# The last expert block adds its rows to the other table, one table is loaded while the last blocks run, and GpSimd makes three of the eight final additions

**Profile.** The page is one execution under the profiler, slowest core; times in us unless marked ns, Lnnn a source line. Parts: engine busy times, 40 slices in busy tenths (PEclk is TensorE's granted clock), DMA queues, the critical chain, the costliest instruction groups (busy, mean ns, idle before and its releaser), DMA issues.

```text
span 2171.7 us, 36325 instructions
## 1 busy us (share of the span) xinstructions
PE 1988.6 (92%) x9592; PEld 1487.5 (68%) x9592; DVE 1574.7 (73%) x2206; ACT 1351.4 (62%) x1952; POOL 942.6 (43%) x869
## 2 busy tenths in 40 slices
PE   4899998888988899989889999999999999999993
PEld 2676666555656566676548888888877888888881
DVE  3752374685556655465539999999988999999985
ACT  2421121555656556423338998999878999899982
POOL 1000011661135410044435666666656666666663
PEclk8999998799999999999999999999999999999997
DMA  7464346732122121397249998889999977789957
GB/s 266 140 181 141 98 145 160 218 80 42 40 50 41 40 78 30 113 192 155 80 129 320 327 368 285 244 259 330 354 333 351 343 234 229 217 233 366 287 147 260
DMA packets 162652, 429.18 MB, mean 198 GB/s; under 512 B 26993, under 2 KB 82033, under 8 KB 137889
## 3 DMA queue, kind: packets, MB, share of 16 engines
q1 hardware_dynamic: 92818, 294.36, 38.0%
q0 software_dynamic: 60048, 116.89, 24.2%
q10 hardware_dynamic: 9712, 16.99, 2.7%
HBM read 360.83 MB, written 96.26 MB: 210 GB/s over the span
## 4 chain that ended last, share of the span: by engine, by line
PE 43%; DMA 7%; DVE 3%; issue 2%; ACT 2%; ACTq 1%; POOL 0%; SPq 0%; DVEq 0%; POOLq 0%
PE ps_d L2099 11%; PE ps_r L2082 7%; PE ps_r L2084 7%; PE ps_r L2083 7%; DMA w_experts<-in_w_exp_down 5%; PE ps_y L2072 3%; PE ps_y L2001 2%; PE ps_g L2020 2%; PE ps_d L2039 1%; DMA x_in<-in_tokens 1%; PE ps_g L2106 1%; ACT w_gate_up_high L1612 1%; ACTq L1321 1%; DVE w_gate_up_low L1844 1%; PE ps_d L2001 1%
## 5 line engine op out<-in xcount | busy, mean ns | idle before, releaser
L1844 DVE TENSOR_TENSOR w_gate_up_low<-w_experts,w_gate_up_high 128x1024 fp32r<-128x1024 f32 x416 | 489.3, 1217 | 20.1 <-ACT w_gate_up_high L1612 20.0
L1612 ACT ACTIVATE w_gate_up_high<-w_experts 128x1024 fp32r x416 | 416.6, 1050 | 38.0 <-SPq L1366 17.4
L2082 PE MATMUL ps_r<-w_gate_up_high,gatheredT_high 128*128 128x512 f32 x832 | 335.2, 403 | 5.5 <-DVE gatheredT_low L1850 5.4
L1501 POOL DMA_INDIRECT y_scratch<-e_y,e_target_index x104 | 281.4, 2705 | 108.5 <-POOL e_target_index L1497 93.0
L2084 PE MATMUL ps_r<-w_gate_up_high,gatheredT_low 128*128 128x512 f32 x832 | 326.1, 392 | 0.0
L2083 PE MATMUL ps_r<-w_gate_up_low,gatheredT_high 128*128 128x512 f32 x832 | 324.2, 390 | 0.0
L975 DVE TENSOR_REDUCE neg_max<-ps_scores 128x1 f32<-128x1280 f32 x128 | 190.2, 1490 | 182.5 <-PE ps_scores L1070 182.4
L1879 DVE TENSOR_TENSOR w_down_low<-w_experts,w_down_high 128x2048 fp32r<-128x2048 f32 x103 | 236.0, 2292 | 44.8 <-ACT w_down_high L1637 44.1
L1487 POOL DMA_INDIRECT gathered<-h_scratch,e_gather_index x106 | 197.2, 1860 | 95.2 <-POOL e_gather_index L1484 90.1
L1637 ACT ACTIVATE w_down_high<-w_experts 128x2048 fp32r x103 | 198.0, 1923 | 36.1 <-issue 36.1
L933 ACT ACTIVATE probs<-ps_scores,neg_max 128x1280 f32<-128x1280 f32 x96 | 127.5, 1329 | 102.1 <-DVE neg_max L975 102.0
(11 more groups left out here) (294 smaller groups left out, 3824.1 us busy)
## 6 DMA issues: line engine op xcount, KB each, us to landing
w_experts<-in_w_exp_gate SPq DMA_DIRECT2D x64, 1024.0 KB, 9.4
w_experts<-in_w_exp_up SPq DMA_DIRECT2D x64, 1024.0 KB, 13.0
w_experts<-in_w_exp_down SPq DMA_DIRECT2D x64, 1024.0 KB, 17.3
w_mod_later<-in_w_mod ACTq DMA_DIRECT2D x32, 512.0 KB, 3.7
w_mod_first<-in_w_mod SPq DMA_DIRECT2D x4, 2048.0 KB, 15.4
w_in_raw<-in_w_in SPq DMA_DIRECT2D x32, 256.0 KB, 3.6
values<-in_tokens SPq DMA_DIRECT2D x10, 512.0 KB, 11.3
k_high_low<-k_scratch POOLq DMA_DIRECT2D x8, 640.0 KB, 7.2
```

Of the source, the lines that this page charges most:

```text
L1501: pool.indirect_dma_start(y_d[u], bass.IndirectOffsetOnAxis(ap=si[u][:, 0:1], axis=0), ye[u][:], None, bounds_check=SEQ + P - 1, compute_o ...
L1612: act.activation(split_slice(eH, j), raw_slice(ring, slot, j), ACT.Copy).then_inc(X["wH"], 1)
L1844: nc.vector.tensor_tensor(split_slice(eL, j), raw_slice(ring, slot, j), split_slice(eH, j).bitcast(F32), ALU.subtract).then_inc(X["wL"], 1)
L2082: nc.tensor.matmul(psR[:], xH[:, k], eH[:, k], start=(k == 0), stop=False)
```

**Timings so far.**

| what | value |
|---|---|
| median of 3 runs | 2174.56 us (2169.73 to 2176.85) |
| profiled execution, first to last instruction (the only time that it has) | 2171.7 us |
| TensorE busy in it | 1988.6 us, 92% |
| VectorE busy | 1574.7 us, 73% |
| GpSimd busy | 942.6 us, 43% |
| mean granted TensorE clock | 0.971 |

**Computes.**

```python
def run_block(args):                       # a block: up to 256 rows here, 128 in the kernel
    tok, wt, e = args
    y = swiglu(h_pad[tok], w_eg[e], w_eu[e], w_ed[e])
    return y * wt[:, None]
...
routed = segment_sum(y_blocks, tok_buf)    # each token's 8 expert rows are added up
y = routed + swiglu(h, w_sg, w_su, w_sd)   # and the shared expert's row
...
x = x + gt2 * rmsnorm(y, g_post_ffn[l])    # the layer's output, 1024 x 1024
```

**Modification.** Three things change together.

1. The last block (`last == 2`, odd) adds its rows to the even table `y_d[0]`. So that it is not in flight with the scatter of the block before it, which goes to the same table, GpSimd first waits for that one too.
2. The odd table is thereby complete one block earlier. `ended` is first counted up in the last block's body, behind the wait for the odd scatter two blocks back, and SyncE then loads all of the odd table (four transfers of 1 MB). The even table is loaded when the last scatter has landed: tiles 0 and 1 alone, then three pairs. The two tables change places in memory. TensorE puts the odd rows of tiles 1, 3, 5 into PSUM first, all three, and adds the even rows later.
3. The residual addition of tiles 1, 3, 5 moves from VectorE to GpSimd, behind GpSimd's two tiny instructions of the next tile. The stores of these tiles wait for it.

```diff
-        yB = b.at("y_tiles_last", [P, 2, D], F32, 92 * K)
-        yA = b.at("y_tiles", [P, 6, D], F32, 104 * K)
-        yo = b.at("y_tiles_odd", [P, NT, D], F32, 128 * K)
+        yo = b.at("y_tiles_odd", [P, NT, D], F32, 92 * K)
+        ya = b.at("y_tiles", [P, NT, D], F32, 128 * K)
...
+        ADDED_BY_POOL = (1, 3, 5)
...
             sp.wait_ge(X["ended"], 1)
-            sp.dma_start(yA[:, 0:2], rows_of(y_d[0], 0, 2)).then_inc(s_even[0][0], 16)
+            for h in range(4):
+                sp.dma_start(yo[:, 2 * h:2 * h + 2], rows_of(y_d[1], 2 * h, 2)).then_inc(s_odd[h][0], 16)
             sp.wait_ge(X["ended"], 2)
             for t in range(2):
-                sp.dma_start(yo[:, t:t + 1], rows_of(y_d[1], t, 1)).then_inc(s_odd[t][0], 16)
+                sp.dma_start(ya[:, t:t + 1], rows_of(y_d[0], t, 1)).then_inc(s_even[t][0], 16)
             for h in range(1, 4):
-                sp.dma_start(yA[:, 2 * h:2 * h + 2] if h < 3 else yB[:], rows_of(y_d[0], 2 * h, 2)).then_inc(s_even[h][0], 16)
-                sp.dma_start(yo[:, 2 * h:2 * h + 2], rows_of(y_d[1], 2 * h, 2)).then_inc(s_odd[h + 1][0], 16)
+                sp.dma_start(ya[:, 2 * h:2 * h + 2], rows_of(y_d[0], 2 * h, 2)).then_inc(s_even[h + 1][0], 16)
             for t in range(NT):
-                sp.wait_ge(s_out, t + 1)
+                if t in ADDED_BY_POOL:
+                    sp.wait_ge(S["pool"], 3 * NT + 2 + ADDED_BY_POOL.index(t) + 1)
+                else:
+                    sp.wait_ge(s_out, sum(1 for v in range(t + 1) if v not in ADDED_BY_POOL))
                 sp.dma_start(out[0, t * P:(t + 1) * P, :], y_tile(t)).then_inc(s_st, 16)
...
                 pool.wait_ge(s_scat[u], i * 16 + 16)
-                pool.sem_inc(X["carry"], 1)
+                pool.sem_inc(X["ended" if last == 2 else "carry"], 1)
...
                 pool.wait_ge(X["y"], n * 2 + 4)
+                if last == 2:
+                    pool.wait_ge(s_scat[0], i * 16 + 32)
                 pool.sem_inc(X["carry"], 1)
-                pool.indirect_dma_start(y_d[u], bass.IndirectOffsetOnAxis(ap=si[u][:, 0:1], axis=0), ye[u][:], None,
+                pool.indirect_dma_start(y_d[0 if last == 2 else u], bass.IndirectOffsetOnAxis(ap=si[u][:, 0:1], axis=0), ye[u][:], None,
...
-            for u in range(2):
-                pool.wait_ge(s_scat[u], count * 16 + 32)
-                pool.sem_inc(X["ended"], 1)
+            pool.wait_ge(s_scat[1], count * 16 + 32)
+            pool.sem_inc(X["ended"], 1)
...
+                if t - 1 in ADDED_BY_POOL:
+                    pool.wait_ge(s_z, ADDED_BY_POOL.index(t - 1) + 1)
+                    nc.gpsimd.tensor_tensor(y_tile(t - 1), y_tile(t - 1), x1_tile(t - 1), ALU.add).then_inc(S["pool"], 1)
...
-                step(nc.vector.scalar_tensor_tensor(y_tile(t), y_sum(t), fm[:, 2, t:t + 1], g2[:], ALU.mult, ALU.mult))
-                nc.vector.tensor_tensor(y_tile(t), y_tile(t), x1_tile(t), ALU.add).then_inc(s_out, 1)
+                scaled = nc.vector.scalar_tensor_tensor(y_tile(t), y_sum(t), fm[:, 2, t:t + 1], g2[:], ALU.mult, ALU.mult)
+                if t in ADDED_BY_POOL:
+                    scaled.then_inc(s_z, 1)
+                else:
+                    step(scaled)
+                    nc.vector.tensor_tensor(y_tile(t), y_tile(t), x1_tile(t), ALU.add).then_inc(s_out, 1)
```

More of the change, by code:

```diff
@@ L1266, in tail @@
             "xT", "xH", "xL", "wH", "wL", "wused", "gu", "silu", "act", "aTp", "aH", "dh", "dl",
-            "dn", "y", "weight", "rows", "target", "landed", "carry", "zeroed", "ended")}
+            "dn", "y", "weight", "rows", "target", "landed", "carry", "ended")}
         s_scat = [b.sem(ph, f"e_scattered{u}") for u in range(2)]
@@ L1272, in tail @@
         s_sumP = b.sem(ph, "f_sum_on_pe")
-        s_y1 = b.sem(ph, "f_odd_tile_loaded")
+        s_z = b.sem(ph, "f_scaled_for_pool")
+        s_y1 = b.sem(ph, "f_second_tile_loaded")
         s_sq = b.sem(ph, "f_sq")
@@ L1282, in tail @@
         used = [(E - u + WS - 1) // WS * 48 for u in range(WS)]
-        s_even = [(s_w[1], used[1]), (s_x1s, NT * 16), (s_h2s, NT * 16), (s_cst, 32)]
-        s_odd = [(s_o, NT * 16), (s_y1, 0), (s_xr, NT * 16), (s_w[2], used[2]), (s_w[3], used[3])]
+        s_odd = [(s_w[1], used[1]), (s_x1s, NT * 16), (s_h2s, NT * 16), (s_cst, 32)]
+        s_even = [(s_o, NT * 16), (s_y1, 0), (s_xr, NT * 16), (s_w[2], used[2]), (s_w[3], used[3])]
         PAIRS = SEQ * TOPK // P // 2
         ON_PE = {1: psT, 3: psY, 5: psD}
+        ADDED_BY_POOL = (1, 3, 5)
         turns = [("o", 0, 0), ("o", 0, 1)]
@@ L1333, in y_tile @@
         def y_tile(t):
-            return yA[:, t] if t < 6 else yB[:, t - 6]
+            return ya[:, t]
         def y_sum(t):
@@ L1339, in wait_even @@
         def wait_even(eng, t):
-            sem, at = s_even[t // 2]
+            sem, at = s_even[t if t < 2 else t // 2 + 1]
             eng.wait_ge(sem, at + 16)
         def wait_odd(eng, t):
-            sem, at = s_odd[t if t < 2 else t // 2 + 1]
+            sem, at = s_odd[t // 2]
             eng.wait_ge(sem, at + 16)
@@ L1512, in _ @@
                     for what in xg:
-                        nc.gpsimd.memset(what[:], 0.0).then_inc(X["zeroed"], 1)
+                        nc.gpsimd.memset(what[:], 0.0).then_inc(S["pool"], 1)
                 if t >= 2:
@@ L1521, in _ @@
             index(1, 1)
-            pool.wait_ge(X["zeroed"], 2)
+            pool.wait_ge(S["pool"], 3 * NT + 2)
             pool.wait_ge(s_h2s, NT * 16)
@@ L2156, in joined, with odd_part @@
                 wait_even(pe, t)
+                for h in range(2):
+                    mm = nc.tensor.matmul(ON_PE[t][:, h], ident[:], y_tile(t)[:, h * 512:(h + 1) * 512], start=False, stop=True)
+                mm.then_inc(s_sumP, 1)
+            def odd_part(t):
+                wait_odd(pe, t)
                 if t == 3:
@@ L2160, in joined @@
                     pe.wait_ge(X["y"], last * 2 + 4)
[L2161 to L2166, removed]
+                for h in range(2):
+                    nc.tensor.matmul(ON_PE[t][:, h], ident[:], yo[:, t, h * 512:(h + 1) * 512], start=True, stop=False)
+            for t in ON_PE:
+                odd_part(t)
             for t in ON_PE:
```

**Estimate beforehand.** The prediction took the chain behind the last expert block as the bound, TensorE's 92% busy time being untouched. +8.7 us in A and +1.6 in B gave +10.3, 2184.9 us on the median; the range was 2175 to 2189.

**After the run.** The kernel needs nearly the same time, 0.43% more.

The changed kernel takes 2184.89 us, the median of 10 runs (2178.74 to 2190.34), against 2174.85 us for the kernel before in 10 runs (2169.73 to 2180.79). The ratio is 1.0043, with a 95% interval of 1.0028 to 1.0058: slower by 10 us. The profiled execution has a span of 2180.3 us, in a run of 2182.13 us.

What follows compares the result with a forecast made beforehand.

Steps and rivals of the forecast that it cites:

- A: From the last block's rows (`e_y`) ready to the last scatter's landing: +8.7 us, bounds +2.4 to +13.1.
- B: From VectorE's first table addition to the end of the last residual addition: +1.6 us, 33.7 against 32.0.
- the gap: From the last scatter's landing to VectorE's first table addition: again 4.37 us.
- GpSimd's additions: Three residual additions moved off VectorE: each holds VectorE 2.1 us, periods between table additions 7.95 us, by trace rows at 443 us.
- The last but one scatter: Slowed by the odd table's load: starts 2119.99, lands 2128.2, which is 6.6 us behind its descriptor work.
- the nearest case: Scatter at 1447.53 beside 3 MB of weight loads, landed 6.6 us behind its work; taken for the last but one scatter.
- The last scatter: Starts 2129.0 behind a deep load backlog, takes 10.2 us against 5.94, lands 2139.2.
- The serial order: The last scatter waits for the one before it on the same table: +2.4 us if neither is slowed.
- end part: The final stretch of B, behind the last of the periods: 11.65 us against 10.8.
- Equal turns: Rival: loads and scatters alternate row for row, each scatter 1.25 us late; A +4.8, total 2181.0 us; chance 0.20.
- unslowed scatters: Rival: loads do not slow the last two scatters, only serial order costs; A +2.4, total 2178.5 us; chance 0.12.
- free additions: Rival: GpSimd's residual additions run without holding VectorE; B 27.6 us, 4.4 less, total 2178.9 us; chance 0.10.

Runs made afterwards that it cites:

- memset kernel: The changed kernel with GpSimd writing ones to tiles 1, 3, 5 instead of adding the residual; 49.98 us from last `e_y` to the end of the span.
- experiment 4: The changed kernel with the odd table loaded only after the last scatter landed, TensorE adding halves together again; ratios to the kernel before 1.0050 and, again, 1.0014.
- experiments 2 and 6: 2: the kernel before with only the three additions on GpSimd, 1.0017. 6: the kernel before with residuals put off, 0.9999 alone, 1.0001 with 2 MB early.
- second kernel of experiment 5: The changed kernel with the first count of `ended` directly behind the issue of the last scatter; 58.51 us from last `e_y` to the end of the span.
- experiment 5: Four versions of the changed kernel with the early odd load moved or cut to 1 MB; 54.92 to 58.68 us from last `e_y` to the end.
- experiment 1: The changed kernel with all eight residual additions on VectorE again; ratio to the kernel before 1.0034.
- third kernel of experiment 5: The changed kernel with the first `ended` counted by a small GpSimd copy behind the last scatter; 58.68 us from last `e_y` to the end.

**Why the prediction was right.**

*Where the time goes.* The forecast was +8.7 in A and +1.6 in B, +10.3 in all and 2184.9 us; measured are +9.24, -1.00 in the gap and +1.54, +9.8 in all, and 2184.89 us. The mechanism is the one that was forecast: both scatters slowed by the load, serial, and VectorE held by GpSimd's additions. That the medians agree to a hundredth is luck; the parts agree to about a microsecond.

*The last but one scatter* was forecast to take 8.2 us and took 10.05. The step that was off is the choice of the nearest case: the one of 1447.53 had its load 0.1 us ahead of the end of the descriptor work, and here it came 0.75 ahead. The prediction placed SyncE's issue at "about 2121.1", 0.5 ahead, and still took the 6.6 us. The table above shows how steep this is. The near case was not a clean one either: a gather starts at 1451.23, while that scatter is in flight.

*The last scatter* was forecast at 10.2 and took 8.92. It was mis-sized the other way. The backlog in front of it ran out: the traffic was 420 GB/s from 2131 to 2133, 209 from 2135 to 2137 and 6 from 2137 to 2139, while the scatter landed at 2138.59. The memset kernel's last scatter, with the load 6.7 us ahead and so more of it left, took 10.27. Whether the median over the expert loop was too high for another reason, such as gathers in flight, was not looked at. The two errors, +1.9 and -1.3, cancel for the most part.

*The serial order* as such: forecast +2.4 as the lower bound of A, measured 2.4 without loads, and 1.1 in the profile in which the last `e_y` came later (experiment 4).

*The gap* was taken as unchanged at 4.37. It was 3.37, but 4.05, 3.76 and 4.27 in three more profiles with the same order of loads, and 3.83 and 3.8 in two with the order of before (experiments 2 and 6). So most of the -1.00 is what moves from one execution to the next, and no run shows that the new order shortens the gap.

*GpSimd's additions.* Forecast: periods of 7.95, measured 7.87; VectorE held for 2.1 us, measured 2.1; end part 11.65, measured 11.84. The ratio of 0.8 for the size and the hold seen at 443 us carried over exactly. The prediction left open whether the scaling or the residual would stand; it was the scaling at all three tiles of the changed kernel. There GpSimd's addition starts 0.03 to 0.06 us ahead of the scaling. In the second kernel of experiment 5 it started 0.17 us behind the scaling of tile 2: that scaling took 1.28 us, GpSimd's addition 3.31 instead of 2.33, the residual addition behind the scaling 3.24 instead of 1.22, and the period was the same 7.85. The first to start runs and the other stands, as the prediction had it: whichever meets GpSimd's addition, one waits. One thing was wrong without a price: the scale of tile 1 was to be ready with 0.4 us to spare, and VectorE waited 0.70 us for it, but the chain of that time runs through tile 2's square and not through tile 1.

*The rivals.* Equal turns and unslowed scatters are out for this kernel by experiment 4 and the table of leads; free additions by experiments 1 and 2. But the unslowed scatter exists: one that had its descriptors out 0.29 us ahead of 4 MB took 5.8 us, as in quiet. What the prediction gave "for" these rivals, the last scatter of before beside 1 MB, was true, but there the load came 0.09 us behind the descriptor work and here 0.75 ahead.

*What the change could have brought.* The stall that the early load removes was 1.5 us, and B is 1.57 us shorter with parts 1 and 2 alone (experiment 1). It was paid for with 2.4 us of serial order and 6.85 of slowed scatters, both on the path.

**What to carry to other kernels.**

Before a load is moved forward to hide it, look at what it hides now: here all but 1.5 us of the table traffic was already under compute, and the early load ran into the one transfer that everything waited for. In these runs a short scatter on the critical path was quick only when the bulk load was issued behind its descriptor work; a signal that comes when that work is done (not when the instruction is issued) gave that order. That alone is not a gain: count what the load then stands in front of. Here it was the even table's rows: from the second to the third kernel of experiment 5 the scatter fell from 11.11 to 5.8 us, and the gap grew from 5.78 to 11.4. And three additions off the busiest engine are no gain if the helper reads the same memory at the same moment: look for a trace row in which the two have met, as the earlier trace rows did here.

**What the runs showed of the hardware.**

- An accumulating scatter of 128 rows of 4 KB lands 5.8 to 6.3 us after its start with 1 to 4 MB of load issued 0.1 to 0.4 us behind its descriptor work, 8.6 us with 1 MB issued 0.37 ahead, and 8.8 to 11.1 us with 4 MB issued 0.64 us or more ahead (table of experiment 5).
- A GpSimd addition over 128x1024 float32 takes 2.33 us and holds a VectorE instruction with two operands on chip that starts 0.03 to 0.06 us behind it for 2.1 us; when it starts 0.17 us behind such a scaling it takes 3.31 itself. A GpSimd memset of the same size (0.95 us) does not hold it, and the VectorE scaling from PSUM does not delay GpSimd's tiny instructions (0.19 and 0.54 us).
- A count that stands behind a scatter in GpSimd's program does not wait for its descriptors: in the changed kernel SyncE's load, released by a count behind the scatter in program order, was issued 0.85 us after the scatter's start and 0.75 ahead of the end of its 1.60 us. In the second kernel of experiment 5 the load came 0.13 us before the profile's start of the scatter.
